# ScalarE's PSUM copy of a transposed attention step, moved one step later in its queue

### What does this kernel compute?

```python
sc = jnp.einsum('bhqd,bhkd->bhqk', q, k).astype(jnp.float32) * scale   # + bias (B)
sc = jnp.where(mask, sc, NEG)
p = jax.nn.softmax(sc, axis=-1)                    # A: p[:, :, 0] - lam * p[:, :, 1]
o = jnp.einsum('bhqk,bhkd->bqhd', p, v)

# NSA
p_c = masked_softmax(s_c, cmp_end[None, :] <= t[:, None])
...
return g_b[..., 0:1] * o_c + g_b[..., 1:2] * o_s + g_b[..., 2:3] * o_w
```

### Which lines change?

ACT's loop over slots runs one slot longer, and in each slot the step whose transposed form is copied is the one lag steps back instead of lag-1. With lag 4 and s even, ACT's order goes from exponential s, copy s-3, exponential s+1, copy s-2 to exponential s, copy s-4, exponential s+1, copy s-3: the copies of the two steps that PE transposes behind the scores of s and s+1 now stand behind the exponentials of s and of s+1. The copy of a finished output bank (L797), tied to the same counter, moves one slot later too. No instruction is added or taken away, and PE's and DVE's orders are the same.

```diff
@@ act_attention(act, names, o_to) @@
             seq, lag = steps(names)
             last = len(seq) - 1
-            for slot in range(len(seq) + lag - 1):
+            for slot in range(len(seq) + lag):
                 if slot <= last:
                     e = seq[slot]
...
-                t = slot - (lag - 1)
+                t = slot - lag
                 if t >= 0 and seq[t].turned:
                     e = seq[t]
                     dst = e.pt()
```

### What did one profiled run look like?

One profiled execution on the slowest core, in us unless ns is written; L12 is line 12 of the kernel. 1 busy time (PEld: TensorE's weight loads), 2 busy tenths in 40 slices (PEclk: granted clock), 3 DMA queues, 4 the chain that ended last, 5 costly groups with the idle time before them and its releaser, 6 DMA issues.

```text
span 2409.6 us, 29961 instructions
## 1 busy us (share of the span) xinstructions
PE 2289.7 (95%) x10984; PEld 1813.4 (75%) x10984; DVE 1213.5 (50%) x2216; ACT 976.6 (41%) x1617; POOL 145.3 (6%) x120
## 2 busy tenths in 40 slices
PE   5899999988998999999999999899999999999997
PEld 4788888866766777888888878687555788888886
DVE  4433334574355455443434646853899654433432
ACT  4433223445466423433223421623788543422321
POOL 1000001201010000100000520000000001000011
PEclk8899999988999999999999999999999999999998
DMA  4332332321201232332332372122000233232331
GB/s 178 111 99 83 109 102 70 115 88 35 72 18 48 83 98 93 105 94 85 103 102 79 113 229 79 53 91 88 1 2 2 71 105 105 87 105 87 105 89 50
DMA packets 213470, 206.78 MB, mean 86 GB/s; under 512 B 4833, under 2 KB 194401, under 8 KB 213121
## 3 DMA queue, kind: packets, MB, share of 16 engines
q1 hardware_dynamic: 210368, 192.31, 25.5%
q0 software_dynamic: 3008, 13.24, 1.7%
HBM read 199.25 MB, written 4.19 MB: 84 GB/s over the span
## 4 chain that ended last, share of the span: by engine, by line
PE 82%; DVE 9%; ACT 4%; issue 3%; DMA 1%; POOL 0%; SPq 0%; ACTq 0%; DVEq 0%; POOLq 0%
PE ps L865 25%; PE ps L866 24%; PE ps L867 24%; DVE Sm L820 2%; PE ps L725 2%; PE ps L737 2%; DVE wlo L615 2%; ACT whi L608 1%; PE ps L1036 1%; DMA wraw<-in_w_in 1%; DVE st L842 1%; PE ps L1076 1%; PE ps L1028 1%; DMA xin<-in_x 1%; DVE Sm L849 0%
## 5 line engine op out<-in xcount | busy, mean ns | idle before, releaser
L615 DVE TENSOR_TENSOR wlo<-wraw,whi 128x2048 fp32r<-128x2048 f32 x192 | 440.4, 2294 | 416.1 <-ACT whi L608 416.1
L865 PE MATMUL ps<-hH,whi 128*128 128x512 f32 x1528 | 602.0, 394 | 16.2 <-DVE wlo L615 12.0
L866 PE MATMUL ps<-hL,whi 128*128 128x512 f32 x1528 | 597.3, 391 | 0.0
L867 PE MATMUL ps<-hH,wlo 128*128 128x512 f32 x1528 | 597.1, 391 | 0.0
L608 ACT ACTIVATE whi<-wraw 128x2048 fp32r<-128x2048 f32 x192 | 366.9, 1911 | 445.7 <-PE ps L867 437.9
L865 PEld LDWEIGHTS ps<-hH,whi 128*128 128x128 f32 x1528 | 287.7, 188 | 85.4 <-DVE wlo L615 17.7
L866 PEld LDWEIGHTS ps<-hL,whi 128*128 128x128 f32 x1528 | 288.0, 188 | 61.0 <-issue 1.2
L867 PEld LDWEIGHTS ps<-hH,wlo 128*128 128x128 f32 x1528 | 287.7, 188 | 61.0
L866 PE MATMUL ps<-gL,whi 128*128 128x512 f32 x608 | 236.7, 389 | 0.0
L867 PE MATMUL ps<-gH,wlo 128*128 128x512 f32 x608 | 236.7, 389 | 0.0
L865 PE MATMUL ps<-gH,whi 128*128 128x512 f32 x608 | 236.7, 389 | 0.0
(11 more groups left out here) (333 smaller groups left out, 2653.0 us busy)
## 6 DMA issues: line engine op xcount, KB each, us to landing
wraw<-in_w_in SPq DMA_DIRECT2D x45, 1024.0 KB, 5.0
wraw<-in_ffn_wg SPq DMA_DIRECT2D x22, 1024.0 KB, 5.1
wraw<-in_ffn_wu SPq DMA_DIRECT2D x22, 1024.0 KB, 5.1
wraw<-in_w_up SPq DMA_DIRECT2D x16, 1024.0 KB, 5.4
wraw<-in_w_down SPq DMA_DIRECT2D x16, 1024.0 KB, 5.2
wraw<-in_ffn_wd SPq DMA_DIRECT2D x16, 768.0 KB, 4.6
wraw<-in_w_gate SPq DMA_DIRECT2D x12, 1024.0 KB, 5.0
wraw<-in_ffn_wd SPq DMA_DIRECT2D x16, 640.0 KB, 4.3
```

The costliest lines, as they stand in the source:

```text
L615: dve.tensor_tensor(wlo[s][:, :], wraw[s][:, :], f32(whi[s][:, :]), ALU.subtract).then_inc(w_lo[s], 1)
L865: pe.matmul(o, lh, rh, start=start, stop=False)
L866: pe.matmul(o, lh, rl, start=False, stop=False)
L867: return pe.matmul(o, ll, rh, start=False, stop=stop)
```

### What were the times without the change?

| | |
|---|---|
| time, median of 3 runs | 2411.89 us (2409.61 to 2412.89) |
| the profiled execution | 2411.41 us, span 2409.6 us |
| PE busy | 2289.7 us (95%) |
| DVE busy | 1213.5 us (50%) |
| ACT busy | 976.6 us (41%) |
| the chain that ended last | PE 82%, DVE 9%, ACT 4%, issue 3%, DMA 1% |

### What was predicted before the run?

In NSA (194 us) TensorE was busy 180, VectorE 171, ScalarE 153: little room, the lead changing between TensorE and VectorE. Sum: -4, -1 first block, +1 later copies, +1 TensorE, about -3 us: 2409 us, range 2402 to 2416.

### Faster or slower?

New time over old: 1.0071, so slower.

The changed kernel took 2428.78 us (median of 6 runs, 2424.15 to 2433.75) against 2411.40 us for the kernel before (6 runs, 2409.61 to 2414.35). The ratio is 1.0071, with a 95% interval of 1.0052 to 1.0089: slower by 0.7%, some 17 us. In this document PE is TensorE, DVE VectorE and ACT ScalarE.

The account below looks back on a forecast made before the run.

Parts of the forecast that it names:

- the price of the later copies: Attention parts: copies, next transposes in that bank and products with the values come up to one step later; about 1 us lost.
- the strongest way to the other side: NSA: copies behind mask-waiting exponentials delay TensorE's transposes, 0.1 us at some 130 copies, 10 us later; slower by over 0.2%: 0.20.
- The gain: NSA and cross attention: ScalarE's copies no longer wait for transposes, so exponentials come sooner; 4 us won, at most 8.
- the 1 us that TensorE was to take back: NSA: TensorE, itself busy 180 of 194 us, takes back part of the time won; 1 us.
- The first block: Its shorter attention parts work alike; estimated about as much again at most, entered in the sum as 1 us won.

### Why was the prediction wrong?

**What was forecast.** About 3 us faster (2409 us, 2402 to 2416): 4 us won in NSA and cross attention and 1 in the first block because exponentials no longer queue behind copies that wait for TensorE, 1 us lost to later copies, 1 us taken back by TensorE. Measured was 2428.78 us, about 17 us slower (ratio 1.0071, 1.0052 to 1.0089).

Below, "at equal clock" means that differences in TensorE's granted clock are taken out, at 1.63 us for each thousandth, the slope common to the 113 runs of eight kernels.

**The main cause.** A copy does not only feed the product with the values; it also empties one of only two PSUM banks that the transposes share. With its copy behind one more exponential, which itself waits for its mask (18.6 us of such waits in NSA and cross attention, 1.7 before), the bank comes free too late. TensorE, which works in order, stops at the transpose, and the product with the values and the next scores come late behind it. In NSA and cross attention transposes waited 14.8 us for copies where they had not waited at all, and VectorE's wait for scores went from 5.9 to 19.9 us. With a third bank for the transposes in these two parts the new order cost 3.5 us at equal clock (1.0 by the medians) over a control with the same banks. With two banks it cost 10.3 us (10.6 by the medians; ratio 1.0046, 1.0030 to 1.0061). So about two thirds of the loss there is the wait for the bank; by the profiled executions alone it is about half, by the medians nine tenths.

**The step that failed: the price of the later copies.** The prediction put it at 1 us, since products with the values waited only 2.6 us for copies. Those 2.6 us are 15 gaps of 0.17 to 0.21 us before a weight load, and 52 more such loads have gaps of 0.16 to 0.26 us with no wait at all; they price nothing. The product was also the wrong consumer. In the kernel's program the transposes of a step wait for the same copy as the product with the values right behind them (where one is due), so with two banks a late copy stops the transposes first. And a wait of 0 says only that the copy was in time, not by how much. The kernel before shows no wait of a transpose for a copy in these parts, but the copy had ended only 1.25 us (median) before the transposes began, and the copies follow each other at 1.25 us. One place later in ScalarE's queue used that up: the transposes of 62 of 158 steps then began within 0.2 us of the end of the copy, and 24 waits of 0.6 us on average stand in the profile. The price there was 10.3 us net at equal clock. That is of the size of the 10 us that the prediction named as the strongest way to the other side, and by the same mechanism; it gave a result slower by over 0.2% a chance of one in five. Its sum for that way, 0.1 us at each of some 130 copies, is 13 us and not 10, and the waits were fewer and longer than that.

**The gain: there at the copies, but it did not reach the end.** ScalarE's copies in NSA and cross attention waited 11.1 us for TensorE before and 1.6 us after. VectorE's wait for exponentials in the division fell from 4.0 us in the line that the prediction went by to 1.7 us, and in a second line from 0.9 us to none. But ScalarE then stood 16.9 us longer before exponentials whose masks were not there. VectorE came earlier to masks whose scores were not there: 14.0 us more wait for scores against 3.2 us less for exponentials is 10.8 us more waiting. The two parts took 12.9 us longer in that pair of executions, of which up to 4.4 go to the lower clock. No run shows the 4 us that were forecast as won, nor the 1 us that TensorE was to take back, by themselves.

**The first block.** Forecast was 1 us won; with the new order in its three attention parts alone the kernel took 2420.28 against 2413.22 us (ratio 1.0033, 1.0018 to 1.0048), 5.0 us more at equal clock. In the banded attention transposes waited 3.4 us for copies and in the memory attention 1.4 us, and in the differential attention products with the values 1.7 us (0.7 before). That the same wait for the bank is the cause was not tested there with a third bank.

**What was left with three banks.** Of the 3.5 us nothing is seen once the products with the values stand two steps later as well, where the clocks are equal: at 0.970 the new order then took 2424.2 us and the old one 2425.6 and 2425.8 us. By the medians that kernel was 8.7 us slower than its control, at lower clocks (0.967 to 0.970 against 0.970 to 0.976). Whether the new order brought the lower clock is not settled.

**The clock's share.** The six runs of the change had a mean granted clock of 0.9732, the 49 runs of the kernel before 0.9745. At 1.63 us for each thousandth that is about 2 us of the 17; 13.5 us remain at equal clock, and the rest is what the fit and the smaller set of runs beside the change leave. The clock fell to its lower level for 10.2 us in NSA, where TensorE's busy time had dropped to 1.96 of 3.40 us shortly before; the profiled execution of the kernel before has no such stretch there. That TensorE's new idle time brings it about was not tested by itself, and a kernel with the old order and three banks had a stretch of the same length elsewhere in NSA.

### What carries over to other kernels?

Before an instruction is moved later in a queue, list everyone who waits for it, those who want its source buffer back as well as those who want its result, and measure for each how long it had been done when it was first needed. A consumer with no wait in the profile is not one with room: here the wait was 0 and the median margin 1.25 us, one place in the queue. With two buffers shared by an in-order engine the margin can be less than one step, and what is lost is paid by whatever stands behind the blocked instruction, here the scores that VectorE needed.

A shorter wait on one engine is a gain only if that engine's next wait does not grow by as much: add up all its waits, before and after.

### What did the hardware show beyond that?

Time at the lower TensorE clock cost about a third of itself in this kernel, over its runs (1.63 us for 4.8 us). A single stretch of 10.2 us in NSA went with 4.4 us of delay in the changed kernel, and one of the same length with 3.9 us in the kernel with three banks and the old order. Executions of one and the same kernel had granted clocks from 0.972 to 0.977 and took 2408.5 to 2420.4 us. A comparison of single executions of such kernels has to look at the clock first.
